# A fused decoder step: the time-step projection in four column groups, and the state pairs begun two slabs later

**Trace summary.** One profiled execution on the slowest core, in us unless ns is written; L12 is line 12 of the kernel. 1 busy time (PEld: TensorE's weight loads), 2 busy tenths in 40 slices (PEclk: granted clock), 3 DMA queues, 4 the chain that ended last, 5 costly groups with the idle time before them and its releaser, 6 DMA issues.

```text
span 1870.7 us, 32330 instructions
## 1 busy us (share of the span) xinstructions
PE 1824.6 (98%) x12428; PEld 1647.5 (88%) x12428; DVE 1100.2 (59%) x1930; ACT 704.1 (38%) x1056; POOL 237.9 (13%) x259
## 2 busy tenths in 40 slices
PE   9989999999998999999899999999999999999998
PEld 6867777777666999976699999999999999999998
DVE  6788879664446555444346656555555655456554
ACT  3000152543334344333234544433344445444444
POOL 1024200001214131000032100000000000002300
PEclk9989999999999999999999999999999999999999
DMA  7323443456565658557645555555555555554553
GB/s 235 102 90 113 144 151 120 135 175 186 176 184 171 233 185 278 163 207 267 244 150 166 162 166 167 159 167 163 162 168 159 166 150 168 177 165 157 170 167 96
DMA packets 157954, 316.45 MB, mean 169 GB/s; under 512 B 16938, under 2 KB 39482, under 8 KB 152931
## 3 DMA queue, kind: packets, MB, share of 16 engines
q1 hardware_dynamic: 136098, 295.75, 51.1%
q10 hardware_dynamic: 21771, 19.54, 3.3%
HBM read 300.78 MB, written 14.89 MB: 169 GB/s over the span
## 4 chain that ended last, share of the span: by engine, by line
PE 85%; DVE 4%; ACT 2%; POOL 1%; issue 1%; DMA 0%; ACTq 0%; SPq 0%; POOLq 0%; DVEq 0%
PE bank L1195 20%; PE bank L1197 20%; PE bank L1196 20%; PE bank L727 18%; PE bank L1296 2%; DVE va L2333 2%; PE bank L1308 1%; PE bank L1318 1%; DVE raw_lo L2399 1%; DMA kv<-in_cache_mem_v 0%; PE bank L796 0%; PE bank L1108 0%; PE bank L1142 0%; POOL hbuf L685 0%; DVE s L2513 0%
## 5 line engine op out<-in xcount | busy, mean ns | idle before, releaser
L1195 PE MATMUL bank<-hhi,whi 128*128 128x288 f32 x2128 | 630.9, 296 | 1.9 <-DVE hlo L2676 1.5
L1196 PE MATMUL bank<-hlo,whi 128*128 128x288 f32 x2128 | 627.8, 295 | 0.0
L1197 PE MATMUL bank<-hhi,wlo 128*128 128x288 f32 x2128 | 625.7, 294 | 0.0
L2573 DVE TENSOR_TENSOR wlo<-raw,whi 128x1024 fp32r<-128x1024 f32 (+1 forms) x270 | 329.8, 1222 | 373.5 <-ACT whi L1708 373.0
L1708 ACT ACTIVATE whi<-raw 128x1024 fp32r<-128x1024 f32 (+1 forms) x270 | 283.1, 1049 | 506.2 <-PE bank L1197 504.3
L1195 PEld LDWEIGHTS bank<-hhi,whi 128*128 128x128 f32 x2128 | 398.7, 187 | 2.9 <-issue 1.7
L1197 PEld LDWEIGHTS bank<-hhi,wlo 128*128 128x128 f32 x2128 | 400.8, 188 | 0.0
L1196 PEld LDWEIGHTS bank<-hlo,whi 128*128 128x128 f32 x2128 | 399.5, 188 | 0.1
L727 PE MATMUL bank<-hT,raw 128*128 128x288 f32 x1024 | 258.3, 412 | 2.8 <-ACT xbr_b L1558 2.8
L727 PEld LDWEIGHTS bank<-hT,raw 128*128 128x128 f32 x1024 | 195.6, 193 | 60.1 <-issue 6.7
L727 PE MATMUL bank<-khi,mhi 128*128 128x512 f32 x256 | 107.1, 418 | 14.5 <-DVE raw_lo L2399 14.5
(11 more groups left out here) (503 smaller groups left out, 2354.4 us busy)
## 6 DMA issues: line engine op xcount, KB each, us to landing
raw<-in_ffn_w_down SPq DMA_DIRECT2D x86, 512.0 KB, 3.8
raw<-in_ffn_w_gate SPq DMA_DIRECT2D x80, 512.0 KB, 3.6
raw<-in_ffn_w_up SPq DMA_DIRECT2D x80, 512.0 KB, 3.6
raw<-in_w_in SPq DMA_DIRECT2D x64, 512.0 KB, 3.7
raw<-in_xa_wk SPq DMA_DIRECT2D x32, 512.0 KB, 3.9
raw<-in_xa_wv SPq DMA_DIRECT2D x32, 512.0 KB, 4.2
raw<-in_w_out SPq DMA_DIRECT2D x32, 512.0 KB, 3.9
raw<-in_xa_wq SPq DMA_DIRECT2D x32, 512.0 KB, 3.9
```

Of the source, the lines that this page charges most:

```text
L1195: pe.matmul(out, lhsT=wh[:, wo:wo + P], rhs=xh, start=first, stop=False)
L1196: pe.matmul(out, lhsT=wh[:, wo:wo + P], rhs=xl, start=False, stop=False)
L1197: return pe.matmul(out, lhsT=wl[:, wo:wo + P], rhs=xh, start=False, stop=last)
L2573: tt(wlo[:, s % 2, wsl], raw[:, s % 4, wsl], whi[:, s % 2, wsl].bitcast(F32), ALU.subtract)\
```

**Timings so far.**

- time, median of 3 runs: 1871.39 us (1871.01 to 1872.41)
- the profiled execution's own time: 1872.59 us
- its span in the profile: 1870.7 us
- mean granted TensorE clock: 0.991
- TensorE busy: 1824.6 us (98%)
- VectorE busy: 1100.2 us (59%)
- ScalarE busy: 704.1 us (38%)
- GpSimd busy: 237.9 us (13%)

**Task.**

```
h = _rmsnorm(x, p['norm_mix_w'])
a_v, a_g, b_u, c_z, c_xbc, c_dt = jnp.split(h @ p['w_in'], IN_SPLITS, axis=-1)
ya, conv_a_buf = _conformer_conv(a_v, a_g, ...)          # 31 taps
yb, s5_re, s5_im = _s5(b_u, s5_re, s5_im, ...)           # 32 groups of 64 complex states
yc, conv_c_buf, ssd_state = _mamba2(c_z, c_xbc, c_dt, ...)
x = x + jnp.concatenate([ya, yb, yc], axis=-1) @ p['w_out']
...                                                      # cross attention, ConvFFN
```

**Patch.** The time-step projection loads 32 columns of weights for each of its 16 products (its own 16 and the next piece's 16, with a zeroed 17th piece at the end) and writes to one of four groups of 32 partitions of the bank in turn. ScalarE copies the bank to `sqt`, and a product with the selector `sel` after slab 2 adds the four groups up into the first 16 partitions. GpSimd now writes `sel` at the start, where VectorE wrote it in the next stage. `S5_AT` goes from 15 to 17: each `s5_in` and `s5_out` comes two slabs later.

```diff
--- before.py
+++ after.py
@@ -50,7 +50,7 @@
 
 
 SERIES = {
-    "act_setup": (("s5_exp", 2), ("s5_sin", 2), ("dt_act", 5), ("s5_bus", 4), ("tap_a", 8), ("s5_gelu", 4),
+    "act_setup": (("s5_exp", 2), ("s5_sin", 2), ("dt_copy", 1), ("dt_act", 5), ("s5_bus", 4), ("tap_a", 8), ("s5_gelu", 4),
                   ("mem_sq", 2), ("mem_s", 1), ("memn", 2), ("tap_c", 24), ("compact", 3), ("ex_read", 10),
                   ("m_hi", 16)),
     "act_mixers": (("conf_sq", 4), ("conf_s", 1), ("conf_silu", 4), ("cat_a_hi", 4), ("gate_s", 2),
@@ -197,7 +197,7 @@
         uT = alloc(mixers, "uT", [P, 4, T])
         zs = alloc(mixers, "zs", [P, YT, T])
         xc = alloc(mixers, "xc", [P, 12, T])
-        wdt = alloc(mixers, "wdt", [P, KT, NH])
+        wdt = alloc(mixers, "wdt", [P, KT + 1, NH])
         dtr = alloc(mixers, "dtr", [NH, 3, T])
         tokT = alloc(mixers, "tokT", [P, 9, NH])
         diag = alloc(mixers, "diag", [NH, NH])
@@ -364,7 +364,7 @@
         DG = 8
         SQ_AT = FT - DG
 
-        S5_AT = 15
+        S5_AT = 17
         XTURNS = 9
 
 
@@ -444,7 +444,7 @@
             def first_states():
 
                 with nc.allow_non_contiguous_dma(reason="16 columns of w_in"):
-                    sp.dma_start(wdt[:, :, :], w_in.rearrange("(k p) n -> p k n", p=P)[:, :, GROUP_DT:D_IN])\
+                    sp.dma_start(wdt[:, 0:KT, :], w_in.rearrange("(k p) n -> p k n", p=P)[:, :, GROUP_DT:D_IN])\
                       .then_inc(S("wdt_loaded"), 16)
                 def hist_load(dst, src):
                     sp.dma_start(dst, src).then_inc(S("hist_loaded"), 16)
@@ -619,6 +619,10 @@
             me.step(pool.affine_select(out=g4[:, :], in_=g4[:, :], compare_op=ALU.is_ge, fill=0.0,
                                        base=15, pattern=[[32, 4]], channel_multiplier=-1))
             me.sync()
+            for r in range(4):
+                me.link(pool.tensor_copy(sel[NS * r:NS * (r + 1), :],
+                                         ident[NS * r:NS * (r + 1), NS * r:NS * (r + 1)]))
+            me.link(pool.memset(wdt[:, KT, :], 0.0))
             pool.memset(bpad[:, :, :, :], 0.0).then_inc(S("consts"), 1)
             pool.wait_ge(*at("consts", 2))
 
@@ -883,11 +887,17 @@
                     pe.transpose(B[6][:, 224:348], rows[0:124, 2, :], ident[0:124, 0:124]).then_inc(S("s0_t"), 1)
 
                     pe.wait_ge(*at("wdt_loaded", 16))
+                    pe.wait_ge(*at("consts", 2))
                     for k in range(KT):
                         pe.wait_ge(*at("hmix", k + 1))
-                        q = mm(B[7][0:NH, 0:T], wdt[:, k, :], hT[:, k, :], k == 0, k == KT - 1)
+                        r = NS * (k % 4)
+                        q = pe.matmul(B[7][r:r + NS, 0:T], lhsT=wdt[:, k:k + 2, :].rearrange("p k n -> p (k n)"),
+                                      rhs=hT[:, k, :], start=k < 4, stop=k >= KT - 4, tile_position=(0, r))
                     q.then_inc(S("dt_mm"), 1)
                 if x == 2:
+
+                    pe.wait_ge(*at("dt_copy", 1))
+                    mm(B[7][0:NH, 0:T], sel[:, 0:NH], sqt[:, :]).then_inc(S("dt_mm"), 1)
 
                     pe.wait_ge(*at("s0_turned", XTURNS + 1))
                     pe.wait_ge(*at("hist_loaded", 16 * 9))
@@ -1530,6 +1540,8 @@
             a(sc[:, 6, :], sc[:, 4, :], ACT.Sin, scale=0.5).then_inc(S("s5_sin"), 1)
             a(sc[:, 7, :], sc[:, 5, :], ACT.Sin).then_inc(S("s5_sin"), 1)
 
+            sc_.wait_ge(*at("dt_mm", 1))
+            a(sqt[:, :], B[7][:, 0:T], ACT.Copy).then_inc(S("dt_copy"), 1)
             sc_.wait_ge(*at("hcol_loaded", 32))
             a(hcol[:, 2:3], hcol[:, 0:1], ACT.Exp).then_inc(S("dt_act"), 1)
             sc_.wait_ge(*at("dt_dve", 1))
@@ -2145,7 +2157,7 @@
                 turned(XTURNS + 2 + half, *dsts)
 
 
-            v.wait_ge(*at("dt_mm", 1))
+            v.wait_ge(*at("dt_mm", 2))
             v.wait_ge(*at("dt_act", 1))
             ts(R_RAW, B[7][0:NH, 0:T], hcol[:, 1:2], None, ALU.add).then_inc(S("dt_read"), 1)
             v.wait_ge(*at("dt_read", 1))
@@ -2474,8 +2486,6 @@
             def sample_tokens():
                 v.wait_ge(*at("btok", 3))
                 v.wait_ge(*at("bsel", 2))
-                for r in range(4):
-                    me.step(v.tensor_copy(sel[NS * r:NS * (r + 1), :], ident[NS * r:NS * (r + 1), NS * r:NS * (r + 1)]))
                 me.link(v.memset(cm[:, :, :], 0.0))
                 masked_c(0)
                 masked_b(0)
```

**Predicted.** TensorE was taken to bound the stage, apart from two waits for VectorE. 5 + 3.3 = 8.2 us sooner, less 3.3 us at slab 48, leaves about 4.9 us: 1866.5 us predicted, between 1863.0 and 1870.0.

**After the run.** The edit hardly moved the run time (-0.26%).

| | before | after |
|---|---|---|
| median | 1871.68 us (11 runs, 1870.24 to 1876.07) | 1867.42 us (11 runs, 1866.19 to 1869.33) |
| ratio to before | | 0.9974 (95% interval 0.9966 to 0.9982) |
| span of the profiled execution | 1870.7 us | 1864.6 us |
| mean granted TensorE clock | 0.991 | 0.991 |

A forecast was written before the change was run, and what follows sets the result against it.

The forecast's parts named there:

- The projection's own time: Time-step projection: from 7.9 us to about 2.5 us for 32 instructions, plus about 0.5 us sum; TensorE gains about 5 us.
- VectorE's start: Before the transposes of slab 7: VectorE sits idle 7.89 us, so its tables come about 5 us sooner.
- The wait ahead of the second state pair: Second pair: bank free at about 113.5 us, TensorE there at 113.7; 7.62 us wait goes, with 3.3 us clock cost.
- The wait at slab 48: TensorE at slab 48 comes 16 us earlier, VectorE's msum 8.2 us earlier; wait grows from 2.81 to about 10.5 us.
- The clock behind slab 48: Behind the longer wait at slab 48: the clock should halve again and give about 3.3 us back.
- The sum: Net gain: 8.2 us sooner minus 3.3 us given back, about 4.9 us, close to the projection's gain alone.
- The strongest way to no gain: Groups overlap only two at a time, longer low clock at slab 48: about 1.5 us left, time 1870 us.

**Why the prediction was right, and which of its sizes were off.**

The measured gain, 4.9 us by the ratio of 0.9974 (0.9966 to 0.9982), comes from the time-step projection: TensorE spends 2.08 us on it and 0.59 us on the added sum, where it spent 7.87 us. With the column groups alone, and the state pairs left at slab 15, the kernel took 1867.09 us, ratio 0.997 (0.9958 to 0.9982), so the whole gain is there without the later pairs. With the later pairs alone it took 1873.29 us against 1872.74 us, ratio 1.0 (0.9991 to 1.001): no gain.

**The projection's own time.** The prediction put the 32 instructions at about 2.5 us and the added sum at 0.5 us, a net gain of about 5 us. They took 2.08 us instead of 7.87, and the sum 0.59 us; the products behind it started 5.10 us sooner. Four groups thus brought the time down 3.8 times. The Trainium skill, page "TensorEngine Tiling (Array Packing)", section "Theoretical Speedup", gives up to four times for a dimension of at most 32; the 3.8 here agree.

**VectorE's start.** The prediction had VectorE's tables come 5 us sooner, because VectorE sat idle for 7.89 us before the transposes of slab 7. That idle time fell to 2.84 us, and the tables came 5.04 us sooner. That the gain would have stopped there without such slack is an argument; no run took the slack away.

**The wait ahead of the second state pair.** TensorE waited there for VectorE; the wait was to go, 7.62 us and the low clock behind it. It went. But TensorE came to the pair at 115.2 us and not at 113.7 us. The reason is a term that the prediction left as it was: the small 32-row products after slab 10. They put the clock at 0.50 in the kernel before too, but in the trace of the changed kernel it stayed there for longer: throughout from 72 to 80 us and for part of the next 4 us (0.77 in the mean), where the kernel before shows 0.50 throughout from 80 to 84 us and for parts of the windows beside it (0.69 and 0.96). From the first of these products to the first state pair the changed kernel took 38.29 us (67.91 to 106.20), and the kernel with the later pairs alone 36.65 us (73.04 to 109.69) for the same instructions, 1.6 us less. TensorE reached the pairs 1.6 us later by that, and VectorE's `msum`, which follows the pairs, came 6.5 us sooner and not 8.2. (The prediction's addends, 5 and 3.3, make 8.3; the two halves of the change alone moved `msum` by 5.32 and 2.98 us, 8.30 together.) This step's size was off by 1.6 us. Why the low stretch was longer was not tried.

**The wait at slab 48.** There TensorE waits for an eviction by ScalarE, which stands behind VectorE's `msum`. The wait was to grow from 2.81 us to about 10.5 us, TensorE coming 16 us sooner and the eviction 8.2. It grew to 10.35 us, from smaller terms: TensorE came 14.1 us sooner (256.38 to 242.30) and the eviction 6.5. That this wait holds the lead was shown by moving `msum` up by 8.0 us in VectorE's order: the wait fell to 3.12 us, slab 48 began 8.0 us sooner, and the kernel took 1859.46 us, ratio 0.9927 (0.9912 to 0.9942).

**The clock behind slab 48.** The prediction gave 3.3 us back to a halved clock. The clock did fall to 0.50, but was back at full level by 256 us, 3.3 us behind the wait's end, and the 48 instructions took 13.50 us where 11.88 is their time at full clock: 1.6 us. This size was off by 1.7 us, in the other direction. With the later pairs alone a wait of the same length, 10.40 us, was followed by some 6 us at the low level and cost 3.05 us, so one wait has no fixed price; what sets it was not tried. The Trainium skill, page "TensorE: Matmul & The Clock Gate", section "Part 1: The HAM clock gate", says that how many matmuls run at the low clock when a kernel starts varies between runs of the same kernel. Here no kernel was traced twice, so no run shows that; the 1.6 and 3.05 us are from two kernels, in mid-kernel.

**The sum.** 8.2 - 3.3 was predicted, 6.5 - 1.6 was measured, 4.9 us both times. Gain and cost both came out smaller than predicted, by about the same amount, so that the net agrees this closely is luck. The mechanism held: what the two moved slabs gained ahead of the second pair was spent again at slab 48, first as waiting, then at the low clock.

**The strongest way to no gain.** The prediction named groups that overlap only two at a time, and a longer low clock at slab 48. Two at a time would have left about half of the 7.87 us, by an estimate; the 2.08 us rule that out. The low clock at slab 48 went the other way, to a shorter one.

**What to carry to other kernels.**

A saving on the busiest engine lasts only as far as the next wait for another engine; look whether that engine also starts sooner, as VectorE did here by its idle 7.89 us. A wait that is removed by reordering is worth nothing if a later wait hangs on the same engine's order: follow the chain to the next place where the two meet, and move what that place waits for. Narrow products on one contraction were worth spreading over column groups here even with a copy and a sum added (7.87 us against 2.08 and 0.59), since an idle engine made the copy in time.

**What the runs showed of the hardware.**

Each kernel was traced in one execution, so these are single cases and no rule. A wait of 2.81 us at slab 48 left the clock at full level (11.88 us for the 48 instructions behind it), while one of 3.12 us in the run with `msum` moved was followed by a low clock and 14.82 us for the same instructions. So the longest wait was not the dearest: 10.35 us of waiting cost 1.6 us behind it, 3.12 us of waiting cost 2.9 us. Windows of the run with `msum` moved, behind its wait:

```profile
244.00:248.00 4.00, 3.31 (x7) 0.50 0.11 44
248.00:252.00 4.00, 4.00 (x12) 0.67 0.01 4
```

Nor did the length of a wait alone decide whether the clock fell. Ahead of the memory-key stage the kernel before waited 2.97 us and went on at full clock; the changed kernel waited 2.98 us and the clock fell. The kernel before, then the changed kernel:

```profile
340.00:344.00 4.00, 2.19 (x9) 1.00 0.06 24
...
336.00:340.00 4.00, 3.10 (x9) 0.73 0.00 0
340.00:344.00 4.00, 4.00 (x18) 0.84 0.29 90
```

The clock also fell while TensorE was recorded as busy throughout. After slab 10 of the changed kernel come 64 matmul instructions (32 products) on 32 rows of weights and 32 columns; from 68 to 72 us TensorE was busy 4.00 of 4.00 us at 0.95, and from 72 to 76 us 4.00 of 4.00 us at 0.50.
